# Decode values of a hybrid decoder's mixer: 512-column products from block-diagonal layouts

## The edit

`spread` issues one product of 512 columns for a half of a unit's samples, two for each unit, where four of 128 columns stood (eight for each unit). The stationary column now picks all rows of one unit (`R_UNIT`), and the moving operand is a block-diagonal layout of the value rows, 128 x 1024: in block b only the rows of sample b are not zero. VectorE builds one such layout for each of the three groups of units, thus three times a layer (`value_blocks`: the value rows times a 0/1 table `R_SAMPLE`), in temporary memory for group 0 and in the ring slot of the last projection piece for groups 1 and 2. The first is built during the projection (j == 44), the second after the third mLSTM unit's update (i == 1), the third after `value_low(2)` (i == NH + 1). `read_out` and `update` stay as they are.

```diff
--- before.py
+++ after.py
@@ -64,6 +64,7 @@
 C_ID, C_ONES, C_EPS, N_FIRST = 0, 128, 256, 258
 C_ROT, C_COS, C_SIN, C_RET, C_TIE, N_CONST = 258, 386, 650, 914, 2450, 2514
 R_ID, R_MASK, R_SEL, N_ROUND = 0, 128, 256, 320
+R_UNIT, R_SAMPLE = R_SEL + 16, R_SEL + 48
 UNITS = NH + SP + RH
 STATE_SLOTS = 4
 POSTS, GATED = NH + 2 + RH, NH + RH
@@ -159,6 +160,7 @@
         convR = view("convR", CONV_T * NT, F32R, conv_at)
         tmp_at = (nc.sbuf_base + 31) // 32 * 32
         tmp = sb("tmp", KT * NT)
+        vdiag = [view("vdiag0", NB * P, F32R, tmp_at)]
         vrow = [view(f"vrow{g}", P, F32R, tmp_at + 4 * a) for g, a in enumerate((1024, 1152, 1536))]
         constR = sb("constR", N_ROUND, dt=F32R)
         stream_at = (nc.sbuf_base + 31) // 32 * 32
@@ -249,6 +251,13 @@
         m_silu, m_act, m_turn, m_hi, m_lo, out_hi, out_lo, m_scat, m_add = (sem(n) for n in (
             "m_silu", "m_act", "m_turn", "m_hi", "m_lo", "out_hi", "out_lo", "m_scat", "m_add"))
         y_out = sem("y_out")
+
+        def values_of(l, g):
+
+            if g == 0:
+                return vdiag[0]
+            at = (LAYER_PIECE[l] + N_PROJ - 1) % BUFS * PIECE
+            return (wH, wL)[g - 1][:, at:at + NB * P]
 
         def bank(b, lo=0, n=512, rows=P, r0=0):
             return ps[r0:r0 + rows, b * 512 + lo:b * 512 + lo + n]
@@ -694,7 +703,7 @@
                     pe.wait_ge(ml_w, n + 1)
                     if h == 0:
                         pe.wait_ge(nden_done, l + 1)
-                        pe.wait_ge(v_low, 3 * l + 2)
+                        pe.wait_ge(v_low, 2 * (3 * l + 1) + 1)
                     else:
                         pe.wait_ge(ml_h, n)
                     blocks3(bank(6, 0, SEQ), lambda st: mV(h)[:, st, 0:P], mS(h))
@@ -793,15 +802,13 @@
 
                     g, first = (0, 0) if u < NH else (1, NH) if u < NH + SP else (2, NH + SP)
                     if u == first:
-                        pe.wait_ge(v_low, 3 * l + g + 1)
+                        pe.wait_ge(v_low, 2 * (3 * l + g) + 2)
                     for hf in range(2):
                         n = 2 * (l * UNITS + u) + hf
                         if u:
                             pe.wait_ge(dec_S, n - 1)
-                        for b in range(NB // 2):
-                            part, at = divmod((u - first) * NB + hf * (NB // 2) + b, 32)
-                            ins = pe.matmul(bank(hf, b * P, P), row_of(part, at), vrow[g][:, :], start=True, stop=True)
-                        ins.then_inc(dec_bc, 1)
+                        one = constR[:, R_UNIT + u - first:R_UNIT + u - first + 1].to_broadcast([P, P])
+                        pe.matmul(bank(hf), one, values_of(l, g)[:, hf * 512:(hf + 1) * 512], start=True, stop=True).then_inc(dec_bc, 1)
 
                 def value_rows(g, b, lo, n):
 
@@ -833,7 +840,7 @@
                     if p == 1:
                         value_rows(2, 7, 384, RH * NB)
                     elif p == 2:
-                        pe.wait_ge(v_low, 3 * (l + 1))
+                        pe.wait_ge(v_low, 2 * (3 * l + 2) + 1)
                     tiles = post_group(p)[1]
                     for j in range(tiles):
                         ins = pe.matmul(bank(7, 0, NT), ones, nrm[:, post_tile(p) + j * NT:post_tile(p) + (j + 1) * NT], start=j == 0, stop=j == tiles - 1)
@@ -1810,6 +1817,14 @@
                         ins = dve.tensor_tensor(vrow[g][96:n + 64, :], bank(b, lo, P, n - 32, 32), f32(vrow[g][64:n + 32, :]), ALU.subtract)
                     ins.then_inc(v_low, 1)
 
+                def value_blocks(g):
+
+                    if g == 1:
+                        dve.wait_ge(piece_done, Q0 + N_PROJ)
+                    dve.wait_ge(v_low, 2 * (3 * l + g) + 1)
+                    dve.tensor_tensor(values_of(l, g).rearrange("p (b n) -> p b n", b=NB), f32(vrow[g][:, :]).unsqueeze(1).to_broadcast([P, NB, P]),
+                                      f32(constR[:, R_SAMPLE:R_SAMPLE + NB]).unsqueeze(2).to_broadcast([P, NB, P]), ALU.mult).then_inc(v_low, 1)
+
                 def rotate(m):
                     h, jj = divmod(m, 2)
                     i, n = (Q_R, K_R)[jj] + h, 2 * l * RH + m
@@ -1853,6 +1868,9 @@
                         values_in(0, V_ML, NH)
                     elif j == 43:
                         value_low(0, 2, 0, NH * NB)
+                    elif j == 44:
+                        dve.wait_ge(const_round, 1)
+                        value_blocks(0)
                     elif j == 53:
                         value_low(1, 7, 0, SP * NB)
                     elif j == 22:
@@ -1994,6 +2012,9 @@
                         values_in(2, V_R, RH)
                     elif i == NH + 1:
                         value_low(2, 7, 384, RH * NB)
+                        value_blocks(2)
+                    elif i == 1:
+                        value_blocks(1)
                     if i >= NH:
                         post_scale(i - NH)
                     if i > NH:
@@ -2412,7 +2433,10 @@
     idx = np.arange(P)
     k[:, R_ID:R_ID + P] = np.eye(P)
     k[:, R_MASK:R_MASK + P] = np.where(idx[:, None] <= idx[None, :], 0.0, MASKED)
-    k[idx, R_SEL + 32 * (idx // 64) + idx % 32] = 1.0
+    at = idx[idx % 32 < 12]
+    k[at, R_SEL + 32 * (at // 64) + at % 32] = 1.0
+    k[idx, R_UNIT + 4 * (idx // 64) + idx % 32 // NB] = 1.0
+    k[idx, R_SAMPLE + idx % NB] = 1.0
     return k
 
 
```

## The program it belongs to

```python
# mLSTM (SSD and retention alike): one decode token, 8 samples, state 128 x 128 each
cm_new = decay * cm + einsum('bhs,bshv,bshd->bhvd', w_end, v, k)   # outer product v (x) k
h      = einsum('bht,bhvd,bthd->bthv', ...)                        # reading of the state
```

## The kernel as it stood

| | |
|---|---|
| time, median of 3 runs | 1887.62 us (1887.24 to 1889.54) |
| the profiled execution | 1890.83 us, span 1889.0 us |
| mean granted TensorE clock | 0.973 |
| TensorE busy | 1806.4 us, 96% of the span |
| VectorE busy | 1293.4 us, 68% |
| ScalarE busy | 1061.6 us, 56% |
| chain that ended last, TensorE | 78% |
| chain that ended last, VectorE | 12% |
| chain, `spread` (L803) | 1% |
| chain, `read_out` (L822) | 2% |

### One profiled run, no edit

How to read it: one execution, slowest core, us unless ns; L and a number is a source line. 1 busy time by engine, 2 the same in 40 slices (tenths; PEclk the granted TensorE clock), 3 DMA queues, 4 the chain that set the end, 5 groups by cost and what they waited for, 6 DMA issues and landing times.

```text
span 1889.0 us, 30804 instructions
## 1 busy us (share of the span) xinstructions
PE 1806.4 (96%) x12287; PEld 1647.6 (87%) x12287; DVE 1293.4 (68%) x1844; ACT 1061.6 (56%) x1709; POOL 372.7 (20%) x334
## 2 busy tenths in 40 slices
PE   7999989999899998999999999889999999999997
PEld 6999979998799997999989998778888888888886
DVE  4765776542556556665866442589989989998986
ACT  4444455443455454445455443457777777776774
POOL 4970332000000005951232000040004003000000
PEclk9999989999899999999979999989999999999998
DMA  7544345547645554544346547649988988997993
GB/s 299 179 163 164 134 135 189 203 146 298 248 165 181 177 172 154 201 161 157 135 129 201 182 166 289 243 136 367 364 319 300 373 325 284 377 354 270 357 350 143
DMA packets 73602, 434.07 MB, mean 230 GB/s; under 512 B 8372, under 2 KB 13044, under 8 KB 33012
## 3 DMA queue, kind: packets, MB, share of 16 engines
q1 hardware_dynamic: 71332, 425.19, 62.7%
q0 software_dynamic: 2128, 6.92, 1.1%
HBM read 407.59 MB, written 24.48 MB: 229 GB/s over the span
## 4 chain that ended last, share of the span: by engine, by line
PE 78%; DVE 12%; DMA 6%; ACT 3%; issue 1%; SPq 0%; DVEq 0%; ACTq 0%
PE ps L582 14%; PE ps L1140 14%; PE ps L583 14%; PE ps L584 13%; PE ps L1166 6%; DVE wL L302 5%; DMA ring<-x_down_dram 2%; PE ps L562 2%; DMA ring<-x_gu_dram 2%; PE ps L822 2%; PE ps L1123 2%; DVE stream L1897 1%; PE ps L1180 1%; PE ps L803 1%; DMA ring<-w_v_dram 1%; ACT wH L296 1%
## 5 line engine op out<-in xcount | busy, mean ns | idle before, releaser
L302 DVE TENSOR_TENSOR wL<-ring,wH 128x1024 fp32r<-128x1024 f32 (+1 forms) x704 | 839.5, 1217 | 388.1 <-ACT wH L296 381.8
L296 ACT ACTIVATE wH<-ring 128x1024 fp32r<-128x1024 f32 (+1 forms) x704 | 712.2, 1027 | 280.2 <-PE ps L584 117.9
L582 PE MATMUL ps<-hH,wH 128*128 128x264 f32 x1376 | 400.7, 291 | 14.3 <-DVE hL L1680 7.8
L583 PE MATMUL ps<-hL,wH 128*128 128x264 f32 x1376 | 392.4, 285 | 0.0
L584 PE MATMUL ps<-hH,wL 128*128 128x264 f32 x1376 | 392.0, 285 | 0.0
L1140 PE MATMUL ps<-wH,projR 128*128 128x512 f32 (+1 forms) x1152 | 295.3, 378 | 0.0
L582 PEld LDWEIGHTS ps<-hH,wH 128*128 128x128 f32 x1376 | 261.1, 190 | 23.0 <-issue 19.0
L583 PEld LDWEIGHTS ps<-hL,wH 128*128 128x128 f32 x1376 | 261.7, 190 | 0.6
L584 PEld LDWEIGHTS ps<-hH,wL 128*128 128x128 f32 x1376 | 260.5, 189 | 0.0
L582 PE MATMUL ps<-projR,wH 128*128 128x264 f32 (+1 forms) x816 | 240.3, 294 | 16.4 <-DVE projR L2052 7.7
L1140 PEld LDWEIGHTS ps<-wH,projR 128*128 128x128 f32 x1152 | 209.5, 188 | 33.3 <-ACT wH L296 0.3
(11 more groups left out here) (365 smaller groups left out, 2396.0 us busy)
## 6 DMA issues: line engine op xcount, KB each, us to landing
ring<-x_gu_dram SPq DMA_DIRECT2D x96, 1024.0 KB, 6.7
ring<-x_down_dram SPq DMA_DIRECT2D x60, 1024.0 KB, 6.5
ring<-w_in_dram SPq DMA_DIRECT2D x56, 1024.0 KB, 4.9
ring<-x_gu_dram SPq DMA_DIRECT2D x48, 768.0 KB, 5.7
ring<-w_gu_dram SPq DMA_DIRECT2D x22, 1024.0 KB, 4.9
stream<-states_dram SPq DMA_DIRECT2D x32, 512.0 KB, 4.2
ring<-w_out_dram SPq DMA_DIRECT2D x16, 1024.0 KB, 5.0
o_states_dram<-stream SPq DMA_DIRECT2D x32, 512.0 KB, 4.3
```

The costliest lines, as they stand in the source:

```text
L296: act.activation(wH[:, buf * PIECE:buf * PIECE + n], slot(s, half * n, n), ACT.Copy).then_inc(hi_ready, 1)
L302: dve.tensor_tensor(wL[:, buf * PIECE:buf * PIECE + n], slot(s, half * n, n), f32(wH[:, buf * PIECE:buf * PIECE + n]), ALU.subtract).then_ ...
L582: pe.matmul(dst, wh, high(k0 + k), start=k0 + k == 0, stop=False)
L583: pe.matmul(dst, wh, low(k0 + k), start=False, stop=False)
```

## A guess before measuring

The prediction took VectorE to bound the mLSTM units and TensorE, with the spread, the later SSD and retention units. Spreads saving 7.5 us less 3 us for layouts gave about 5 us saved: 1882.7 us, range 1874 to 1890.

## Timing with the edit

The edit hardly moved the run time (-0.39%).

The changed kernel takes 1879.88 us (median of 10 runs, 1876.06 to 1886.9), the kernel before 1887.43 us (median of 10; one of these ten took 2892.84 us, the other nine 1883.48 to 1892.77). The ratio is 0.9961, with a 95% interval of 0.9943 to 0.9979: 7.4 us faster. A second series of 12 runs beside 23 runs of the kernel before gave 1881.78 us and 0.9964 (0.9946 to 0.9982).

The account below looks back on a forecast made before the run.

Parts of the forecast that it names:

- In the mLSTM units the chain runs through VectorE and the spread is not in it: mLSTM units: the chain runs through VectorE's outputs and eight updates, without `spread`; VectorE busy 11.47 of 13 us.
- A 512-column product takes 0.23 us at full clock, about 0.47 at half: `spread` on TensorE, SSD and retention units: two such products take 0.47 us for 0.84, at half clock 0.93 for 1.90.
- The shorter spreads bring 7 to 8 us net: Seven chain spreads of layer 0, ten of layer 1, about 21 us: 10 us would go, partly hidden, so 7 to 8.
- The layouts cost 3 us: 1.2 a layer in the mLSTM units, 0.4 a layer for the third: Three VectorE multiplications a layer, 1.22 us each: first free in the projection, second 2.4 us in all, third about 0.4 a layer.
- The clock may fall earlier, as TensorE is thinner in the mLSTM units, and then the time ends at 1891 us: Risk: half clock starts earlier or holds longer; three more SSD units there, some 3 us extra each, end at about 1891 us.
- the sum: Whole kernel: 7.5 us from shorter spreads less 3 us for layouts, about 5 us saved, giving 1882.7 us.

## Looking back

### Why it came out so, and where the prediction held

The change made the kernel 7.4 us faster (1887.43 to 1879.88 us, ratio 0.9961, interval 0.9943 to 0.9979); in a second series it was 6.6 us (1888.33 to 1881.78 us). The main cause lies in one stretch, the SSD and retention units, which went from 158.2 to 144.0 us over both layers in the profiles (146.2 us in a second profile of the changed kernel), while the mLSTM units lost 2.1 us to the building of layouts. Two things work together in it: the decode values are spread in less of TensorE's time (0.46 us a unit in place of 0.84 at full clock), and TensorE is at half clock for less time (20 us, and 26 in the second profile, in place of 47.5; over all runs of the second series 10 us less in the whole execution). The estimate below gives the clock about 4 us of the second series' 6.6 and the shorter spread, less the layouts, the rest.

Two kernels show that each of the two gains on its own. With the 512-column products each issued twice, the spread lasts at least as long as before and VectorE still builds the layouts, yet the time was 1888.40 us (ratio 0.9981, interval 0.9964 to 0.9997) and the mean clock rose from 0.9723 to 0.9789. With two products of 128 columns for each half of a unit, the spread is as short as in the changed kernel (0.40 us at full clock) and the mean clock stayed that of the kernel before (0.9734 against 0.9733), yet the time was 1885.25 us (ratio 0.9978, interval 0.9963 to 0.9993).

How much the clock is worth can be estimated from single runs, as each has its time and its mean clock. Twice what the clock lacks to 1.00, times the span, is the time at half clock in the whole execution. Among runs of one and the same kernel, 1 us more of it went with 0.39 us more time (0.42 and 0.46 us in the two series of the kernel before, 52 runs, correlation 0.88; 0.20 to 0.46 us in the single kernels). With this figure the difference of each kernel to the runs of the kernel before beside it falls into a part that goes with the clock and a rest. The times are means here and not medians, in us; the time has a standard error of 1.3 to 2.1, the half clock of 3.0 to 4.5, the rest of 0.8 to 1.3:

| kernel | time | at half clock | goes with the clock | rest |
|---|---|---|---|---|
| layouts built, spread as before | +9.1 | +17.6 | +6.9 | +2.2 |
| layouts built, each 512-column product twice | -3.8 | -25.0 | -9.8 | +6.0 |
| layouts built, two 128-column products for a half | -4.0 | -0.7 | -0.3 | -3.8 |
| the changed kernel, second series | -6.6 | -10.2 | -4.0 | -2.6 |
| the changed kernel without the second and third layout | -15.3 | -18.3 | -7.1 | -8.2 |
| 512-column products in the mLSTM units alone | -3.5 | -7.4 | -2.9 | -0.6 |

The split is an estimate: with 0.20 us the clock has 2.0 of the changed kernel's 6.6 us, with 0.46 us it has 4.7. It shows where the kernels differ, though. Between the first row and the second lie 13 us, and the clock accounts for all of it and more. The shorter spread gains 6.0 us in the rest column where the products stay at 128 columns (first row to third). Where they have 512 it gains 8.6 us (second row to fourth), but the time at half clock grows again by 15 us, so the two do not simply add up. From the third row to the fourth, from short to wide products at a spread as short, it is 3.5 us by the medians and not clear of noise. Why the products of 512 columns go with more full clock stays open: they differ from the others in width, in number and in weight loads together.

Point by point:

- *In the mLSTM units the chain runs through VectorE and the spread is not in it.* Right. With the wide products there alone the time was 1886.32 us against 1889.82, a difference that is not clear of noise (ratio interval 0.9966 to 1.0004).
- *A 512-column product takes 0.23 us at full clock, about 0.47 at half.* 0.23 measured (0.46 for two); at half clock 0.57 (1.15 for two), a fifth more than predicted. The Trainium skill, "TensorE: Matmul & The Clock Gate", section "Back-to-back issue gap", has about 216 ns for 512 columns as the isolated gap at full clock and about 131 ns for a sustained stream; 230 ns were measured, near the first and far from the second. Its section "LDWEIGHTS (loading the stationary operand)" has the load time go by the number of columns of the stationary operand, from which 107 ns is the estimate for 128. The 105 ns (0.84 us for eight) that a 128-column product took here, with a weight load for each, are near that; no run here parts the load from the product.
- *The shorter spreads bring 7 to 8 us net.* Probably too much. The spreads on the chain came down by 12.1 us, but part of that is the clock itself (a spread takes 1.90 us at half clock and 0.84 at full). With the clock's part taken off, 4.8 us lie between the kernel with the layouts and the old spread (+2.2) and the changed kernel (-2.6), with a standard error of 1.2.
- *The layouts cost 3 us: 1.2 a layer in the mLSTM units, 0.4 a layer for the third.* Right as a direct price, and not as the whole. The second layout stands with 1.13 us on the chain, and a layer's mLSTM units went from 33.5 to 34.6 us. Layouts added to the old spread cost 9.1 us by the means (1901.22 us by the median), of which 2.2 us are left when the clock's part is taken off. The changed kernel without the second and third took some 9 us less (1876.77 us); 3.1 us of that go with the clock, and 5.6 us are more than the 2 to 3 us of VectorE's time. What the excess is stays open; it rests on 6 runs of another series.
- *The clock may fall earlier, as TensorE is thinner in the mLSTM units, and then the time ends at 1891 us.* This was named as a risk, but the sum had no term for the clock, and that is the step that failed. TensorE's busy time in the mLSTM units went from 32.1 us of 33.5 to 29.9 of 34.6, and the clock stayed at 1.00. Behind them the half-clock time went down by 21 to 27 us in the profiles, and by 10 us over the runs of the second series: some 4 us of time. The route to the other side was real, though: the layouts with the old spread took it (17.6 us more at half clock).

So the forecast of 1882.7 us came near the 1879.88 measured partly by luck. The sum of spreads and layouts had about 5 us, and with the clock's part taken off 2.6 us are left, with a standard error of 0.8; the clock, counted as nothing, gave back about 4 us. The two errors went in opposite directions.

### What to carry to other kernels

A stretch in which TensorE waits now and then for other engines is priced with its clock: before adding up durations, find the half-clock stretches in the busy table, and what TensorE waited for ahead of them. Three instructions of 1.2 us a layer on another engine cost 8 us here over two layers, where the spread stayed as it was, and an estimated 7 of it by way of the clock. A change of this kind is judged by many runs, and by the mean clock of each beside its time: single runs of the kernel before went from 1875 to 1909 us (and one took 2892.84 us), and two single profiles showed twice the gain of the medians.

### What was not expected of the hardware

- Busy time of TensorE does not by itself say how the clock will stand. With the layouts and the old spread TensorE was busy 36.4 us of 38.5 in layer 0's mLSTM units and its mean clock was 0.87; in layer 1 of the same run, busy 32.0 us of 34.6, it was 1.00, as in the changed kernel with 29.9 us of 34.6. Nor does one wait say it: the run had the same wait of TensorE for VectorE in both layers' mLSTM units (1.39 and 1.38 us), and the clock fell behind the first alone.
- Time at half clock did not cost its half. 1 us more of it went with about 0.4 us more time among runs of one kernel; if all work took twice as long there, it would be 0.5.
- Eight 128-column products with a weight load each took 0.84 us at full clock, two of 512 columns 0.46 us: a quarter of the products with the same total of 1024 columns, in 55% of the time.
